# Encoder layer on eight cores: the MLP norm's factor moved behind the down projection

**Profile.** How to read it: one execution, slowest core, us unless ns; L and a number is a source line. 1 busy time by engine, 2 the same in 40 slices (tenths; PEclk the granted TensorE clock), 3 DMA queues, 4 the chain that set the end, 5 groups by cost and what they waited for, 6 DMA issues and landing times.

```text
span 4266.5 us, 71933 instructions; the slowest of 8 cores (4251.3 to 4266.5 us)
## 1 busy us (share of the span) xinstructions
PE 4035.7 (95%) x25356; PEld 1758.1 (41%) x25356; DVE 2450.8 (57%) x4023; ACT 2638.0 (62%) x3697; POOL 726.8 (17%) x663
## 2 busy tenths in 40 slices
PE   6996899999999998999999999999899999999999
PEld 3442344444444443444444444444344444444444
DVE  3674565564654686646556465468664655646552
ACT  4568766665765475657666576547665766657630
POOL 0683300000000372000000000037200000000000
PEclk9997999999999999999999999999999999999999
DMA  9689996535435324353353533632435335353353
GB/s 233 137 156 145 173 189 161 199 118 190 139 118 200 141 97 154 114 211 130 124 196 118 194 135 118 209 132 97 161 119 200 129 135 185 117 206 123 118 189 132
DMA packets 183660, 655.15 MB, mean 154 GB/s; under 512 B 13984, under 2 KB 84896, under 8 KB 137632
## 3 DMA queue, kind: packets, MB, share of 16 engines
q1 hardware_dynamic: 129456, 566.67, 39.5%
q0 software_dynamic: 53872, 83.89, 10.6%
HBM read 602.27 MB, written 115.34 MB: 168 GB/s over the span
## 4 chain that ended last, share of the span: by engine, by line
PE 82%; DVE 8%; ACT 5%; issue 2%; DMA 2%; POOL 1%; SPq 0%; DVEq 0%; ACTq 0%; POOLq 0%
PE pall L1051 16%; PE pall L1039 14%; PE pall L930 9%; PE pall L963 8%; PE pall L974 7%; PE pall L858 6%; PE pall L910 4%; PE pall L941 4%; PE pall L985 4%; ACT sb_ov L1134 2%; PE pall L1005 2%; PE pall L996 2%; PE pall L1028 1%; DVE sb_ov L1313 1%; DVE sb_ov L1317 1%
## 5 line engine op out<-in xcount | busy, mean ns | idle before, releaser
L1134 ACT ACTIVATE sb_ov<-pall 128x1024 bf16<-128x1024 f32 x1536 | 1504.9, 1020 | 656.6 <-PE pall L930 644.3
L1051 PE MATMUL pall<-sb_ov 128*128 128x512 bf16 x3072 | 724.1, 380 | 0.0
L1039 PE MATMUL pall<-sb_ov 128*128 128x512 bf16 x2688 | 635.6, 380 | 5.6 <-DVE sb_ov L1359 5.6
L1313 DVE TENSOR_TENSOR sb_ov<-sb_ov 128x1024 bf16<-128x1024 bf16 x768 | 499.3, 692 | 165.1 <-ACT sb_ov L1155 165.1
L930 PE MATMUL pall<-sb_ov 64*128 64x512 bf16 x3072 | 499.2, 392 | 55.1 <-ACT sb_ov L1134 44.7
L1317 DVE TENSOR_TENSOR sb_ov<-sb_ov 128x1024 bf16<-128x1024 bf16 x768 | 494.4, 686 | 0.0
L1401 POOL TENSOR_TENSOR sb_ov<-sb_ov 128x512 bf16<-128x512 f32 x96 | 99.8, 1039 | 2194.6 <-DVE sb_ov L1322 2194.6
L1051 PEld LDWEIGHTS pall<-sb_ov 128*128 128x128 bf16 x3072 | 286.9, 98 | 391.5 <-issue 67.8
L963 PE MATMUL pall<-sb_ov 128*128 128x512 bf16 x1536 | 410.4, 391 | 0.2
L1039 PEld LDWEIGHTS pall<-sb_ov 128*128 128x128 bf16 x2688 | 250.3, 98 | 345.9 <-issue 65.0
L910 PE MATMUL pall<-sb_ov 128*128 128x512 bf16 x1536 | 364.1, 380 | 0.0
(11 more groups left out here) (124 smaller groups left out, 4596.5 us busy)
## 6 DMA issues: line engine op xcount, KB each, us to landing
sb_ov<-wb_up SPq DMA_DIRECT2D x96, 1024.0 KB, 4.9
sb_ov<-wb_down SPq DMA_DIRECT2D x96, 1024.0 KB, 5.2
sb_ov<-k_s SPq DMA_DIRECT2D x96, 512.0 KB, 5.6
sb_ov<-wb_g SPq DMA_DIRECT2D x48, 1024.0 KB, 7.0
sb_ov<-v_s SPq DMA_DIRECT2D x96, 512.0 KB, 4.6
sb_ov<-x SPq DMA_DIRECT2D x48, 512.0 KB, 7.3
sb_ov<-wb_at SPq DMA_DIRECT2D x24, 1024.0 KB, 6.1
sb_ov<-x POOLq DMA_DIRECT2D x12, 2048.0 KB, 11.5
```

The lines of the kernel that those rows point to most:

```text
L1039: r = pe.matmul(bank(b), lhsT=ovb(wlo + k * 512 + (f % 4) * 128, 128), rhs=hT(O_H2T)[:, :, k, :], start=k == 0, stop=k == 7)
L1051: r = pe.matmul(bank(b), lhsT=ovb(O_UT + f * 512 + tt * 128, 128), rhs=ovb(wlo + f8 * 512, 512), start=f == 0, stop=f == 31)
L1134: act.activation(out=ovb(lo, 2048).rearrange("p (m u c) -> p m u c", m=2, u=2)[:, :, u, :], in_=pall[:, b:b + 2, :], func=AF.Exp, scale=0. ...
L1313: v.tensor_tensor(out=two, in0=two, in1=ovb(O_C, 512).unsqueeze(1).to_broadcast([128, 2, 512]), op=ALU.mult).then_inc(S["comb1"], 1)
```

**Old kernel.**

| what | value |
|---|---|
| measured time | 4350.26 us |
| profiled execution, device time | 4268.07 us |
| its span on the slowest core | 4266.5 us |
| spans of the eight cores | 4251.3 to 4266.5 us |
| mean granted TensorE clock of the cores | 0.979 to 0.982 |
| TensorE matmuls busy | 4035.7 us, 95% |
| VectorE busy | 2450.8 us, 57% |
| ScalarE busy | 2638.0 us, 62% |
| GpSimd busy | 726.8 us, 17% |
| TensorE in the chain that ended last | 82% |

**Computes.**

```python
def rmsnorm(x, g):
    y = x * lax.rsqrt(jnp.mean(x * x, axis=-1, keepdims=True) + EPS)
    return y * g
...
x = x + mixed @ w_out          # (2048, 1024) per sequence
h2 = rmsnorm(x, g_mlp)
u = jnp.square(jax.nn.relu(h2 @ w_up))   # D_FF = 4096
return x + u @ w_down
```

**Change tried.** The square's sum is taken for all four tiles of a chunk later, while the up projection runs; one logarithm and one exponential form 1/(mean+eps), the square of the factor, for four tiles. The residual rows are cast to bf16 unscaled and transposed, and the down projection's result is multiplied by that number as it is added to the residual. The yields without work are gone. `put` appends a step, `defer` puts one after so many units of fill.

```diff
--- before.py
+++ after.py
@@ -31,6 +31,7 @@
 O_HB2 = (43520, 44544)
 O_FRC = 43520
 O_RL = 31232
+O_JY = 33280
 O_H2T = 45568
 O_QD = (49664, 50176)
 O_KD = (50688, 52736)
@@ -61,7 +62,7 @@
 B_S, B_O = 4, 5
 LAG = 2
 NU = 64
-PACE = dict(na=6, nd=14, nt=24, left=1, nh=4, na3=6, nd3=10, nt3=24)
+PACE = dict(nd=6, nt=16, nh=4, nd3=4, nt3=12, ny=8, nl=48)
 D_ALL = dict(v=4, cln=18, csub=18, cexp=18, ceps=19, cx=18, cmm=21, ccp=21, comb=21, every=14, every7=12, pv=3, ob=1, ms=4, mln=5, onorm=5, gates=132, ahead=12, x=14, x0=7, x1=4, frc=-2, hc=10, v0=17, mln7=2, on7=3)
 D_FIRST = dict(D_ALL, v=4, cln=19, csub=18, cexp=19, ceps=23, cx=20, cmm=21, ccp=20, comb=23, every=11, every7=10, pv=1, ob=1, ms=5, mln=4, onorm=5, gates=132, ahead=12, x=14, x0=7, x1=4, frc=-2, hc=10, v0=17, mln7=2, on7=3)
 
@@ -260,13 +261,15 @@
                 wdone((g, "at", j // 4), "attn", g, j)
             yield 4
 
-        def norm_a(tt):
+        def cast(tt):
+            put("hby", g, tt)
+
+        def square(tt):
             put("sqy", g, tt)
-            put("lny", g, tt)
-            put("rsy", g, tt)
-
-        def norm_d(tt):
-            put("hby", g, tt)
+
+        def norm():
+            put("lny", g)
+            put("rsy", g)
 
         def tr(tt):
             b = fb()
@@ -319,13 +322,10 @@
                 if tt == 3:
                     wdone((g, "out", ch), "outp", g, tt, ch)
                 yield tick(4)
-            na, nd, nt = (PACE["na"], PACE["nd"], PACE["nt"]) if tt < 3 else (PACE["na3"], PACE["nd3"], PACE["nt3"])
-            defer(na, lambda tt=tt: norm_a(tt))
-            defer(nd, lambda tt=tt: norm_d(tt))
+            nd, nt = (PACE["nd"], PACE["nt"]) if tt < 3 else (PACE["nd3"], PACE["nt3"])
+            defer(nd, lambda tt=tt: cast(tt))
             defer(nt, lambda tt=tt: tr(tt))
             later.sort(key=lambda e: e[0])
-        while len([e for e in later]) > PACE["left"]:
-            yield tick(4)
         for f in range(PACE["nh"]):
             up_half(f, 0)
             yield tick(4)
@@ -334,16 +334,19 @@
         for f in range(PACE["nh"]):
             up_half(f, 1)
             yield tick(4)
+        for tt in range(4):
+            defer(PACE["ny"] * (tt + 1), lambda tt=tt: square(tt))
+        defer(PACE["nl"], norm)
         for f in range(PACE["nh"], 32):
             w = wuse(g, "up", f // 4)
             b = fb()
             put("up_a", g, f, by=0, w=w, b=b)
-            yield 4
+            yield tick(4)
             put("up", g, f, 2, w=w, b=b)
             evict(f, 2, b)
             if f % 4 == 3:
                 wdone((g, "up", f // 4), "up", g, f, 2)
-            yield 4
+            yield tick(4)
         for ch in range(2):
             for pair in ((0, 1), (2, 3)):
                 banks = {tt: fb() for tt in pair}
@@ -363,7 +366,7 @@
         if g + 1 < NTC * nseq:
             put("y_out", g, sem="yst", by=16)
 
-    FILL_COST = 8 * 12 + 64 + 6 + 16 + 6 + 256 + 256
+    FILL_COST = 8 * 12 + 64 + 32 + 224 + 256
 
     def load_qk(H):
         put("q_in", H, sem="qd%d" % (H % 2), by=16)
@@ -1168,14 +1171,20 @@
                                    scale=1.0)._wait_ge(*after("gate", g, t)).then_inc(S["gsig"], 1)
                 elif kind == "sqy":
                     g, tt = key
-                    act.activation(out=ovb(O_HB2[tt % 2], 1024), in_=ovf(O_X1 + tt * 2048, 2048), func=AF.Square,
-                                   accum_out=col(14 + tt % 2))._wait_ge(*after("res1", g, tt, 1)).then_inc(S["sqy"], 1)
+                    if tt == 0:
+                        act.wait_ge(*after("res1", g, 3, 1))
+                        if g > 0:
+                            act.wait_ge(*after("res2", g - 1, 1, 3))
+                    else:
+                        act.wait_ge(*after("sqy", g, tt - 1))
+                    act.activation(out=ovb(O_JY, 1024), in_=ovf(O_X1 + tt * 2048, 2048), func=AF.Square,
+                                   accum_out=col(14 + tt)).then_inc(S["sqy"], 1)
                 elif kind == "lny":
-                    g, tt = key
-                    act.activation(out=col(16 + tt % 2), in_=col(14 + tt % 2), func=AF.Ln, bias=epsc, scale=1.0 / DM)._wait_ge(*after("sqy", g, tt)).then_inc(S["lny"], 1)
+                    g, = key
+                    act.activation(out=sm[:, 18:22], in_=sm[:, 14:18], func=AF.Ln, bias=epsc, scale=1.0 / DM)._wait_ge(*after("sqy", g, 3)).then_inc(S["lny"], 1)
                 elif kind == "rsy":
-                    g, tt = key
-                    act.activation(out=col(16 + tt % 2), in_=col(16 + tt % 2), func=AF.Exp, scale=-0.5)._wait_ge(*after("lny", g, tt)).then_inc(S["rsy"], 1)
+                    g, = key
+                    act.activation(out=sm[:, 18:22], in_=sm[:, 18:22], func=AF.Exp, scale=-1.0)._wait_ge(*after("lny", g)).then_inc(S["rsy"], 1)
                 elif kind == "relu_a":
                     n = 512 if key[2] == 2 else 256
                     if a["before"]:
@@ -1347,8 +1356,9 @@
                     v.tensor_tensor(out=ovf(xo, 1024), in0=bank(a["b"]), in1=ovf(xo, 1024), op=ALU.add)._wait_ge(*after("outp", g, tt, ch)).then_inc(S["res1"], 1)
                 elif kind == "hby":
                     g, tt = key
-                    v.tensor_scalar(out=ovb(O_HB2[tt % 2], 1024), in0=ovf(O_X1 + tt * 2048, 2048), scalar1=col(16 + tt % 2), scalar2=None,
-                                    op0=ALU.mult)._wait_ge(*after("rsy", g, tt)).then_inc(S["hby"], 1)
+                    if tt >= 2:
+                        v.wait_ge(*after("tr2", g, tt - 2))
+                    v.tensor_copy(out=ovb(O_HB2[tt % 2], 1024), in_=ovf(O_X1 + tt * 2048, 2048))._wait_ge(*after("res1", g, tt, 1)).then_inc(S["hby"], 1)
                 elif kind == "h2t":
                     g, tt = key
                     pt = bank(a["b"]).bitcast(BF16)
@@ -1367,7 +1377,10 @@
                 elif kind == "res2":
                     g, ch, tt = key
                     xo = O_X1 + tt * 2048 + ch * 1024
-                    v.tensor_tensor(out=ovf(xo, 1024), in0=bank(a["b"]), in1=ovf(xo, 1024), op=ALU.add)._wait_ge(*after("down", g, ch, tt)).then_inc(S["res2"], 1)
+                    if ch == 0 and tt == 0:
+                        v.wait_ge(*after("rsy", g))
+                    v.scalar_tensor_tensor(out=ovf(xo, 1024), in0=bank(a["b"]), scalar=col(18 + tt), in1=ovf(xo, 1024),
+                                           op0=ALU.mult, op1=ALU.add)._wait_ge(*after("down", g, ch, tt)).then_inc(S["res2"], 1)
 
         def pool_program(pool):
             for kind, key, a in steps:
```

**Predicted.** TensorE was taken to set the time, except around the norm. Gains of 18 us (transposes' wait), 10 us (scores' wait) and 8 us (clock) gave about 35 us, hence 4315 us, range 4290 to 4344.

**Effect.** The edit cost 0.73% of the run time.

The forecast was 4315 us from 4350.26, which is 0.8% faster. Measured, after over before is 1.0073, with an interval of 1.0054 to 1.0093: the kernel became 0.7% slower, about 30 us. By these spans the kernel takes 4256.0 us before (25 dies, 4252.3 to 4258.6) and 4285.8 us after (20 dies, 4283.0 to 4291.7), +29.8 us.

A forecast was written before the change was run, and what follows sets the result against it.

The forecast's parts named there:

- TensorE sets the time, and no matmul is removed: Attention with the previous chunk's rest: TensorE busy 60.00 of 60.00 us in the up projection; matmuls, 95% of span, stay.
- a fall by 10 us: Scores' 44.7 us wait for exponentials: part comes from slots left empty around the norm, estimated at 10 us to win.
- The squares leave the chain to the transposes: Norm, residual to transpose: ScalarE's square, logarithm and exponential leave the chain, and a VectorE cast remains; no separate size.
- 28 of 700 units are idle places, a loss to be recovered: Fill schedule: dropping 28 idle units of 700 puts other matmuls between last output projection and first up projection.
- A third of the transposes' wait stays, 18 of 27 us are won: Transposes' twelve waits for scaled rows, 26.6 us: a third stays as the cast queues behind VectorE's combinations; 18 us won.
- The clock gives back 8 us: Around the norm, granted clock 0.89: 1.6 us lost in one chunk, up to 20 over twelve; 8 us counted.
- The scaled addition takes 748 in place of 689 ns, 6 us, hidden: 96 residual additions from PSUM: 748 instead of 689 ns, 6 us of VectorE, hidden behind eight-matmul stretches.
- The strongest way to the other side: VectorE late; waits return at transposes and first half-width matmuls, two of 2 us per chunk, 48 for 28 removed: 4370 us.

**Why the prediction was wrong.**

The forecast was 35 us faster, and the kernel became 0.7% slower (ratio 1.0073, 1.0054 to 1.0093), about 30 us by the median core span, 4256.0 to 4285.8 us. The main cause is that the change moved work to other places of a fixed, interleaved order, and not what the work itself costs. A unit is one full matmul of the fill, the rest of the previous chunk that is dealt out over the attention's slots. Two moves account for the loss. The four squares of a chunk went from one per 16 units in the output projection to one per 8 units in the up projection; spread 32 units apart they gave back 17.4 us. And the removal of 12 idle units per chunk, with a lower estimate of the fill's cost (672 in place of 700), put the up projection into other attention slots, where exponentials stand behind ReLUs that wait for their matmuls; with 8 of the idle units and the 700 put back the kernel took 14.4 us less. With both remedies together it took 4258.2 us, 2.2 us above before, with the unscaled cast, the late factor and the scaled addition all in place.

Point by point:

- "TensorE sets the time, and no matmul is removed": right as far as it goes, 25356 matmuls in either kernel. But the forecast took from it that the up projection, where TensorE had no idle time, was safe. That was the step that failed first: what the moved instructions do to the exponentials there stood at nothing in the sum. TensorE is saturated there only as long as exponentials come in time, and ScalarE works through its instructions in order. After the change ScalarE stood idle 175.0 us in front of full-width ReLUs whose matmuls weren't done (102.2 before). In one place it idled 1.02 us so while the scores of the exponential behind the ReLU were done, and the next scores then waited for that exponential. The chain that ended last passes from up matmul over ReLU and exponential to scores 44 times after and never before, and the scores' wait for exponentials rose from 44.7 to 81.0 us where a fall by 10 us was forecast. The Trainium skill, Perfetto Trace Analysis, section Sequencer Loop, describes engine instructions that are pushed into a queue and wait there for their semaphores. This trace agrees: the exponential, whose scores had been done for 2.4 us, started only behind the ReLU.
- "The squares leave the chain to the transposes": right, and it has a price that the sum lacked. The forecast counted their removal from one place and never their arrival in the other, 1.06 + 0.2 us each, in a stretch where ScalarE also has the ReLUs. With squares of 8 columns the kernel took 15.6 us less, with full squares spread out 17.4 us less, so it was the burst that cost, not the 51 us of squares.
- "28 of 700 units are idle places, a loss to be recovered": wrong twice. The schedule before had 12 idle units in a fill of 684; the other 16 were only in the estimate. And they were no loss. With the cost estimate at 700 units in both cases, 8 idle units per chunk moved the changed kernel by 57.9 us, and the kernel with the idle units was the faster one (4271.4 against 4329.3 us; 0 against 55 passes over ReLU and exponential). The same matmuls of slots 48 to 80 took 59.3 us with them and 64.3 us without. In the kernel before, the estimate alone, lowered to 672, cost 55.9 us.
- "A third of the transposes' wait stays, 18 of 27 us are won": the wait itself fell further than that, from 26.6 to 4.7 us. What failed is that it was counted alone. All waits of TensorE for VectorE at output projection, transposes and half-width up matmuls were 36 us before (5.8 + 26.6 + 2.9 + 1.0) and 32 us after (15.4 + 10.5 + 4.7 + 1.1). VectorE's combinations, residual additions and casts still stand in one queue, and two PSUM banks serve the fill, so the wait moved to banks not yet emptied. The net gain was about 5 us.
- "The clock gives back 8 us": about right. The slowest core's mean granted clock rose from 0.979 to 0.982 of 2.4 GHz, and the stretches at 1.2 GHz in its record went from 24 (178 us) to 18 (156 us), which is 11 us of full-speed work. The 8 us were set without a reason between the 1.6 and the 20 us of the forecast, so the size is luck.
- "The scaled addition takes 748 in place of 689 ns, 6 us, hidden": right in the kernel after: 748 ns measured, 4.7 us more busy time in all (66.2 to 70.9 us), and on the slowest core nothing waited for it. It is not hidden in every placement: with the 700 units back, TensorE's down projection waited 8.9 us for it, 0.8 us in each of eleven chunks, where it stood behind combinations in VectorE's order. The cast takes 686 ns, the scaling took 746. The Trainium skill, VectorE: DVE Perf Modes, section The perf-mode tier table, puts tensor_tensor with a PSUM operand at single speed and a float32 copy in SBUF at double speed. The trace agrees, as the unscaled addition takes 689 ns for 512 elements per partition and the cast 686 ns for 1024.
- The strongest way to the other side was named as late casts and transposes, with waits of 2 us at transposes and half-width matmuls. The time it gave, 4370 us or 20 us slower, was near the 30 us that came, but by luck, through another mechanism: those waits came to 16 us after, where they were 31 us before.

Open: which collisions of the up projection with the head-by-head events of the attention make one placement 58 us better than another was not isolated one by one. ReLUs in front of ready exponentials are one term and not the only one. The passes of the chain over them were 0 at 4256.0, 4258.2 and 4271.4 us, 44 at 4268.4, 4270.2 and 4285.8 us and 55 at 4329.3 us, but only 22 at 4311.9 us (the kernel before with the estimate at 672), where TensorE instead waited 29.7 us for residual additions at the output projection, 5.8 before. ScalarE's idle time in front of full-width ReLUs is a still looser sign: 160.8 us at 4311.9 us, 175.0 at 4285.8. The idle units were never put back without the 700 units in the changed kernel, so the 14.4 us are not split between the two. Nor is it known whether another placement would turn the shorter norm into a gain.

**What to carry to other kernels.**

In a kernel whose order is fixed ahead and interleaves two streams, price a change by where every moved instruction lands, and look at the in-order engine that the saturated engine depends on in just those slots. A stretch in which TensorE is 100% busy is not safe; ask how far ahead its producer is. Idle places in such a schedule can be holding a good phase: test the pacing numbers alone, in the old kernel and in the new, before crediting or blaming the arithmetic.

**What wasn't expected.**

- A single pacing number, with no instruction changed, moved the kernel before by 55.9 us (1.3%), and 8 workless units per chunk moved the changed one by 57.9 us.
- Squares of 1024 columns on ScalarE, spread out, cost as little as squares of 8 columns (4268.4 and 4270.2 us), although 48 of them take 51 us of busy time.
- One logarithm over four columns takes 307 ns where one over a single column took 294, so a batch of four saves nearly three of them; 72 fewer such instructions were worth nothing here, as ScalarE's count was not the limit.
